# Unused products in two waits of TensorE, and a different order for the first and last expert

### What is the reference?

```python
h = rms_norm(x, norm_attn)             # first thing: mean of squares, then x scaled and transposed
p = h @ w_in                           # one combined projection
...
x = x + merged @ w_out
# experts: top 4 of 32 for each token
logits = rms_norm(x) @ w_router + b_router
top_val, top_e = lax.top_k(logits, 4); probs = softmax(top_val)
for e in range(32):                    # each over the tokens that chose e
    gu = xe @ w_gu[e] + b_gu[e]        # (1024, 2048) weights: 8 MB
    gate, up = split(gu); gate = min(gate, 7); up = clip(up, -7, 7)
    glu = gate * sigmoid(1.702 * gate)
    y += prob * (((up + 1) * glu) @ w_dn[e] + b_dn[e])   # (1024, 1024) weights: 4 MB
return rms_norm(x + y), caches, states
```

### What does the change do?

It has three parts. TensorE gets products of the identity with a matrix of ones, whose result nobody reads: 28 in its first wait, 4 and 5 around the first transposition of tokens, 6 ahead of gate and up of expert 1. The transposition of the activations of expert 0 moves from ahead of gate and up of expert 1 to behind that stage's second chunk. The last call of `expert` no longer gathers and transposes tokens; it keeps the bias products, and raises the two semaphores itself. Beside these, a square root of ScalarE ahead of the router moves in front of the wait that it stood behind.

```diff
--- before.py
+++ after.py
@@ -1030,11 +1030,11 @@
 
 
             for m in range(KD):
+                if m == KD - 1:
+                    link(act.activation(ssq[:, 7:8], ssq[:, 6:7], ACT.Sqrt))
                 act.wait_ge(S("x1_ready"), m + 1)
                 if m >= 2:
                     act.wait_ge(S("ss_step"), m - 1)
-                if m == KD - 1:
-                    link(act.activation(ssq[:, 7:8], ssq[:, 6:7], ACT.Sqrt))
                 signal(act.activation(sq[:, m % 2, :], acc[:, m, :], ACT.Square), "sq_ready")
             act.wait_ge(S("ss_step"), KD)
             link(act.activation(rinv[:, 0:2], bank[4][:, 0:2], ACT.Sqrt, bias=eps[:, :], scale=1.0 / D))
@@ -1105,9 +1105,15 @@
                 return pe.transpose(out, in_, ident[0:m, 0:m])
 
 
+            def keep_busy(at, n):
+
+                for _ in range(n):
+                    mm(bank[at][:, 0:P], ident[:, :], ones[:, :])
+
             pe.wait_ge(S("ident_ready"), 1)
             pe.wait_ge(S("svec_loaded"), 64)
             tr(bank[7][:, 0:72], svec[0:72, :], 72).then_inc(S("sv_ps"), 1)
+            keep_busy(0, 28)
             pe.wait_ge(*after("x_diag", 3))
             pe.wait_ge(*after("sv_ready", 1))
             for k in range(KD):
@@ -1772,6 +1778,15 @@
 
             half_rows = (slice(0, SLOTS), slice(SLOTS, P))
 
+            def biases(v):
+
+                pe.wait_ge(S("brow_loaded"), v * 32 + 32)
+                for gu in range(2):
+                    r = slice(32 + 32 * gu, 33 + 32 * gu)
+                    for hf in range(2):
+                        last = mm(bank[2 + gu][half_rows[hf], :], ones[r, 0:SLOTS], brow[r, hf * HALF:(hf + 1) * HALF], False, False)
+                last.then_inc(S("bias_ps"), 1)
+
             def gather(g, v=None):
 
                 pe.wait_ge(S("Sg_ready"), g + 1)
@@ -1782,12 +1797,7 @@
                     last = mm(bank[0][half_rows[hf], :], Sg[0:NS, 2, :], h2[0:NS, 2, hf * HALF:(hf + 1) * HALF], False, True)
                 last.then_inc(S("xg_ps"), 1)
                 if v is not None:
-                    pe.wait_ge(S("brow_loaded"), v * 32 + 32)
-                    for gu in range(2):
-                        r = slice(32 + 32 * gu, 33 + 32 * gu)
-                        for hf in range(2):
-                            last = mm(bank[2 + gu][half_rows[hf], :], ones[r, 0:SLOTS], brow[r, hf * HALF:(hf + 1) * HALF], False, False)
-                    last.then_inc(S("bias_ps"), 1)
+                    biases(v)
 
             def transpose_tokens(g):
 
@@ -1871,26 +1881,50 @@
                 v0, g0, q4 = pe.snap(q * NE), pe.snap(q * (NE + 1)), pe.snap(q * 4)
                 pe.wait_ge(*after("h2_ready", 3))
                 gather(g0)
+                keep_busy(6, 4)
                 pe.wait_ge(*after("passes_known", 1))
                 passes_now = pe.value_load(npass[0:1, 0:1], min_val=1, max_val=MAX_PASSES)
                 pe.reg_mov(passes, passes_now)
                 transpose_tokens(g0)
+                keep_busy(6, 5)
                 gate_up(v0, g0, {1: lambda: down_biases(0), 3: lambda: down_biases(1),
                                  6: lambda: (pe.wait_ge(S("bd_added"), q4 + 4), gather(g0 + 1, v0))})
                 transpose_tokens(g0 + 1)
 
-                def expert(v, g, home, turns):
-                    transpose_act(v)
+                def expert(v, g, home, turns, last=False, first=False):
+                    if first:
+                        keep_busy(6, 6)
+                        pe.wait_ge(S("gate_clipped"), v + 1)
+                        pe.wait_ge(S("up_clipped"), v + 1)
+                    else:
+                        transpose_act(v)
+
+                    def next_tokens():
+                        if last:
+                            biases(v + 1)
+                            pe.wait_ge(S("Sg_ready"), g + 3)
+                            pe.sem_inc(S("xg_ps"), 1)
+                        else:
+                            gather(g + 2, v + 1)
+
                     gate_up(v + 1, g + 1,
-                            {1: lambda: spread(v), 5: lambda: (pe.wait_ge(S("y_added"), v * 4 + 4), transpose_choice(v)),
-                             6: lambda: gather(g + 2, v + 1)})
-                    transpose_tokens(g + 2)
+                            {1: lambda: (transpose_act(v) if first else None, spread(v)), 5: lambda: (pe.wait_ge(S("y_added"), v * 4 + 4), transpose_choice(v)),
+                             6: next_tokens})
+                    if last:
+                        pe.wait_ge(S("xgs_ready"), g + 3)
+                        pe.wait_ge(S("xgT_ready"), g + 3)
+                        pe.sem_inc(S("xgT_ps"), 1)
+                    else:
+                        transpose_tokens(g + 2)
                     down(v, home, turns)
 
-                with pe.Fori(0, NE // 2 - 1) as e2:
+                for u in range(2):
+                    expert(pe.snap(q * NE + u), pe.snap(q * (NE + 1) + u), u, pe.snap(q * (NE // 2) + 1), first=u == 0)
+                with pe.Fori(0, NE // 2 - 2) as e2:
                     for u in range(2):
-                        expert(pe.snap(q * NE + e2 * 2 + u), pe.snap(q * (NE + 1) + e2 * 2 + u), u, pe.snap(q * (NE // 2) + e2 + 1))
-                expert(pe.snap(q * NE + (NE - 2)), pe.snap(q * (NE + 1) + (NE - 2)), 0, pe.snap(q * (NE // 2) + NE // 2))
+                        expert(pe.snap(q * NE + e2 * 2 + (u + 2)), pe.snap(q * (NE + 1) + e2 * 2 + (u + 2)), u,
+                               pe.snap(q * (NE // 2) + e2 + 2))
+                expert(pe.snap(q * NE + (NE - 2)), pe.snap(q * (NE + 1) + (NE - 2)), 0, pe.snap(q * (NE // 2) + NE // 2), True)
                 last_v = v0 + (NE - 1)
                 transpose_act(last_v)
                 spread(last_v)
```

### Where does the old version spend its time?

One profiled execution on the slowest core, in us unless ns is written; L12 is line 12 of the kernel. 1 busy time (PEld: TensorE's weight loads), 2 busy tenths in 40 slices (PEclk: granted clock), 3 DMA queues, 4 the chain that ended last, 5 costly groups with the idle time before them and its releaser, 6 DMA issues.

```text
span 1542.7 us, 23953 instructions
## 1 busy us (share of the span) xinstructions
PE 1472.7 (95%) x8820; PEld 724.0 (47%) x8820; DVE 518.8 (34%) x1128; ACT 248.8 (16%) x533; POOL 138.6 (9%) x247
## 2 busy tenths in 40 slices
PE   6999999999999999999999999999999999999997
PEld 5666766676888673333333333333333333332323
DVE  1196875523643332222222222212122222221213
ACT  3123554201011121110110100110011011011002
POOL 5200441320221200000000000000000000000000
PEclk9999999999999999999999999999999999999999
DMA  9544554564114568999999999999999999999993
GB/s 268 200 164 163 159 163 144 185 172 141 57 44 155 183 263 341 406 417 417 419 418 416 418 419 417 416 418 419 416 418 420 417 418 418 416 417 419 417 415 149
DMA packets 113485, 483.70 MB, mean 314 GB/s; under 512 B 16037, under 2 KB 20749, under 8 KB 80648
## 3 DMA queue, kind: packets, MB, share of 16 engines
q1 hardware_dynamic: 97744, 450.58, 73.2%
q0 software_dynamic: 9664, 27.24, 6.1%
q10 hardware_dynamic: 6016, 5.07, 1.1%
HBM read 478.86 MB, written 4.08 MB: 313 GB/s over the span
## 4 chain that ended last, share of the span: by engine, by line
PE 61%; DMA 17%; SPq 15%; DVE 4%; issue 2%; ACT 1%; ACTq 0%; DVEq 0%
PE bank L1102 56%; DMA arena<-in_w_gate_up_dram 13%; SPq L497 7%; SPq L480 6%; PE bank L1105 4%; DMA arena<-in_w_down_dram 3%; SPq L486 1%; DVE arena L2088 1%; DVE arena L2080 0%; DMA arena<-in_x_sample_dram 0%; DVE arena L2555 0%; ACT arena L752 0%; DVE arena L2290 0%; DVE arena L2010 0%; DVE top L2009 0%
## 5 line engine op out<-in xcount | busy, mean ns | idle before, releaser
L1102 PE MATMUL bank<-arena 128*64 128x512 f32 (+11 forms) x7570 | 1345.9, 455 | 50.9 <-DMA arena<-in_w_gate_up_dram 27.3
L1102 PEld LDWEIGHTS bank<-arena 128*64 128x64 f32 (+7 forms) x7570 | 614.2, 150 | 688.8 <-issue 511.2
L2509 DVE TENSOR_TENSOR arena<-arena,bank 128x528 f32<-128x528 f32 x128 | 81.5, 698 | 328.4 <-PE bank L1102 328.4
L1105 PEld LDWEIGHTS bank<-ident,arena 128*128 128x128 f32 (+6 forms) x760 | 83.8, 140 | 109.9 <-issue 92.7
L1105 PE MATMUL bank<-ident,arena 128*128 128x128 f32 (+6 forms) x760 | 122.7, 283 | 11.1 <-POOLq L588 5.9
L1056 ACT ACTIVATE arena<-bank 128x512 f32<-128x512 f32 x33 | 19.7, 597 | 594.2 <-PE bank L1102 594.1
L2495 DVE TENSOR_SCALAR arena<-bank 128x512 f32<-128x512 f32 x32 | 22.1, 692 | 198.3 <-PE bank L1102 198.3
L2490 DVE COPY arena<-bank 128x264 f32<-128x264 f32 x32 | 13.9, 433 | 163.8 <-PE bank L1105 163.8
L1073 ACT ACTIVATE arena<-bank 128x512 f32<-128x512 f32 x32 | 19.1, 597 | 199.0 <-PE bank L1102 199.0
L642 POOL DMA_DIRECT2D arena<-in_cache_k_dram x64 | 34.5, 540 | 51.3 <-issue 50.1
L1102 PE MATMUL bank<-arena,ones 1*64 1x512 f32 (+2 forms) x262 | 35.6, 604 | 0.0
(11 more groups left out here) (334 smaller groups left out, 591.8 us busy)
## 6 DMA issues: line engine op xcount, KB each, us to landing
arena<-in_w_gate_up_dram SPq DMA_DIRECT2D x256, 1024.0 KB, 19.8
arena<-in_w_down_dram SPq DMA_DIRECT2D x128, 1024.0 KB, 23.4
arena<-in_w_in_dram SPq DMA_DIRECT2D x12, 2048.0 KB, 9.3
arena<-in_cache_k_dram POOLq DMA_DIRECT2D x64, 128.0 KB, 2.3
arena<-in_cache_v_dram POOLq DMA_DIRECT2D x40, 128.0 KB, 3.0
arena<-in_w_mem_kv_dram SPq DMA_DIRECT2D x2, 2048.0 KB, 8.2
arena<-in_cache_mem_k_dram POOLq DMA_DIRECT2D x8, 512.0 KB, 6.4
arena<-in_w_branch_dram SPq DMA_DIRECT2D x2, 2048.0 KB, 9.3
```

Of the source, the lines that this page charges most:

```text
L1102: return pe.matmul(out, lhsT, rhs, start=start, stop=stop, **kw)
L1105: return pe.transpose(out, in_, ident[0:m, 0:m])
L2509: ve.tensor_tensor(at, at, both(SPREAD_AT[c]), ALU.add).then_inc(S("y_added"), 1)
```

### How long did it take before?

| | |
|---|---|
| median of 3 runs | 1544.27 us |
| the profiled execution's own time | 1544.28 us |
| its span in the trace | 1542.7 us |
| TensorE busy | 1472.7 us (95%) |
| VectorE busy | 518.8 us (34%) |
| ScalarE busy | 248.8 us (16%) |
| GpSimd busy | 138.6 us (9%) |
| moved by DMA | 483.70 MB, mean 314 GB/s |
| TensorE busy from 32 to 565 us | 521.04 of 533.00 us |

### What happened to the run time?

The edit saved 0.61% of the run time.

| | before | after |
|---|---|---|
| median of 4 runs | 1544.19 us | 1535.80 us (1535.25 to 1536.27) |
| ratio | | 0.9939, 95% interval 0.9928 to 0.9951 |
| the profiled execution's own time | 1544.28 us | 1535.87 us |
| its span | 1542.7 us | 1534.3 us |
| first product of a projection | 32.20 us | 26.75 us |

The time fell by 8.4 us. T0 is a good cut: SyncE issues these loads when TensorE has done the last product of the projection ahead of the router. Ahead of it TensorE sets the pace, behind it the weight stream. Between the two profiled executions the gain is 6.25 us up to T0 and 2.1 us behind it.

A forecast was written before the change was run, and what follows sets the result against it. TensorE was taken to set the pace to about 565 us, the weight stream once the experts run. Front 5, experts 0 and 1 3.5, last expert 0, square root 0.2: 8.7 us saved, so 1535.6 us, range 1531.5 to 1541.5.

The forecast's parts named there:

- 5 us remain: Front: 28 unused products in TensorE's first wait make the token transposes behind them run fast; net 5 us saved.
- the forecast of 3 to 4 us: Front: the 28 products begin slow and turn fast after some 3 to 4 us.
- The forecast's own figures, 2 us later and 6.4 us shorter: Front: products end near 15 us instead of 13; token transposes take about 7 us instead of 13.4.
- The strongest way to the other side: Front: half speed until about 29 us regardless; 6.5 us lost, 3.7 won back, 1547.1 us; slower was given 0.05.
- the term of 3.5 us: Experts 0 and 1: both holes in the weight stream close, and the end moves by as much, 3.5 us.
- both holes in the weight stream: Experts 0 and 1: half-speed TensorE releases the first chunk late, so the stream stands still twice, 1.7 and 1.8 us.
- Last expert: 0: Last expert: TensorE waits for the last down chunk, so dropping the gather only lengthens that wait; 0 saved.
- Square root: 0.2: ScalarE's square root ahead of the router, moved earlier: 0.2 us saved.

### Why was the prediction right, and where its terms were off?

**The main cause is TensorE's speed in the first 30 us, and it was forecast.** The prediction said that TensorE starts at half speed although the trace grants full clock, that 28 unused products end this early, and that 5 us remain. They do: with these products added alone, the kernel took 1538.5 us against 1544.5, a ratio of 0.9963 (0.9949 to 0.9978) or 5.7 us, of 8.4 us in all. In the trace the same 128x128 product takes 426 ns up to 9.3 us and 280 ns from 9.4 us on, and one starts 0.213 and then 0.112 us behind the other, which answers to the levels of 1.2 and 2.4 GHz. The speed turned 3.3 us behind the first product; the forecast of 3 to 4 us rested on no row of the kernel before.

The products end at 13.9 us, 0.9 later than the wait they fill (forecast: 15 us). Scaling and transposing the tokens then takes 7.6 us instead of 13.4 (forecast: 7), the same for the memory 3.8 us instead of 5.3, and the wait ahead of the first projection is 0.9 us longer. The first projection begins 5.45 us earlier (forecast: 5). The forecast's own figures, 2 us later and 6.4 us shorter, make 4.4; the memory's 1.4 us and the longer wait are not named in it.

The Trainium skill, page "TensorE: Matmul & The Clock Gate", Part 1, says of this engine: "the default state is throttled, and activity releases the throttle." The trace agrees for the dense products, with 426 ns at the start and 280 ns later; thin products in their place left the engine at half speed (461 ns for a token product). The same part of the Trainium skill's page warns that the recorded clock events have been seen to be unreliable; here the profile of the kernel before shows a granted clock of 1.00 for the first 30 us, while instruction times show half speed.

**TensorE carries the gain to the experts, with something on top by chance.** The prediction let the 5 us pass unchanged to 565 us. Measured there: 6.25 us. The other 0.8 us come from half-speed stretches of 3.4 us in code that the change does not touch: the one that the kernel before had near 258 us was gone in the changed one, and one near 392 us was new. Before, then after (the columns: length, busy times, clock granted, DMA share, GB/s):

```profile
256.00:264.00 8.00, 8.00 (x53) 6.83 (x52) 4.19 (x15) 1.12 (x4) 0.31 (x1) 0.79 0.83 316
```

```profile
252.00:260.00 8.00, 8.00 (x45) 6.66 (x46) 6.04 (x15) 2.37 (x8) 0.00 (x0) 1.00 0.60 228
...
390.00:398.00 8.00, 7.85 (x160) 7.11 (x158) 5.83 (x10) 0.00 (x0) 3.08 (x3) 0.79 0.36 145
```

From the first projection to the first expert loads it is 531.6 us in the traced execution with one such stretch on the way, 532.2 to 533.0 in three with two, and 534.0 in four with three; the one near 258 us cost more than the one near 392 us. With the 28 products at the front the stretch near 258 us stood in two of four traced executions, so its absence in the changed kernel is chance.

The first projection began at 32.0 to 32.7 us in three traced executions without dense products at the front, and at 26.6 to 26.9 us in four with all 28: 5.6 us by the means, which is what the front is worth. The first expert loads lay at 565.2, 566.0 and 566.7 us, and at 559.0, 559.3, 560.6 and 560.7 us: 6.1 us by the means, with the stretches' chance in it.

**The strongest way to the other side was named rightly and did not happen.** It said that the engine might stay slow until 29 us whatever it does, which would cost 2.8 us. It stays slow if it is given the wrong work: with 16 products of 8x8 in the same wait TensorE was occupied without a gap, and yet the token products took 461 ns, the first projection began at 32.7 us and the kernel took 1543.5 us. What was given to the engine decided, not the time that passed.

**Experts 0 and 1: the mechanism was right, the term of 3.5 us too large.** The prediction said that both holes in the weight stream (1.7 and 1.8 us) would close. The time from the first expert loads to the end fell by 2.1 us, from 977.5 to 975.3. The DMA share of the first 60 us of it rose from 0.90 to 0.94, which is 2.4 us; had the holes closed, it would have been 3.5. Over all traces that time is 977.5 and 976.9 us in two executions with the transposition in its old place and 974.7 to 976.5 us in six with it behind the second chunk, so one pair alone is good to about 1 us. With everything but the products at the front, the kernel took 1543.6 us against 1544.5, ratio 0.9996 (0.9987 to 1.0005): by the times the experts' part is not clear of nothing.

Gate and up of expert 0, the same 82 instructions on TensorE before and after:

```profile
579.51 17.54 PE L1102 MATMUL bank<-arena 128*64 128x512 f32 x82 [0.78 <-ACT arena L1061]
```

```profile
573.60 16.14 PE L1102 MATMUL bank<-arena 128*64 128x512 f32 x82
```

Three things made the term too large:

- Half speed at the first chunk cost 1.4 us (17.54 against 16.14), where the forecast had 1.7.
- The unused products are not free. With 9 of them around the first transposition, TensorE reaches its first weight chunk 5.51 us behind the start of the gather instead of 5.08, so 0.4 of the 1.4 us is paid back, and the first group of eight loads begins only 1.1 us sooner.
- The moved transposition comes back behind the second chunk. The second group of eight begins 3.2 us sooner, but TensorE then transposes, waits 0.87 us for ScalarE, and spreads, before it releases the third chunk. The eight issues take 19.75 us instead of 18.22.

The products and the moved transposition could be told apart. With the products beside the experts taken out the step from the first to the second group of loads was the same 20.64 us, against 23.85 before, so this gain is the transposition's. Without them a half-speed stretch stood at the first chunk of expert 0, and the loads began 1.0 us later; yet in an execution of the old order without any of them no such stretch came, and the first eight loads began 16.3 us behind the first expert loads, sooner than the 16.6 with the products. Those nine products guard against something that does not always happen, and by the times (1537.5 us without, intervals overlapping) their worth is not shown.

**Last expert: 0 was right.** TensorE waits for the last down chunk there in every trace, and from that chunk to the end it is 29.35 us after, 29.37 before, and 29.3 with the gather put back. That kernel took 1537.2 us, 1.4 more than the changed one, but its profiled execution lost time well ahead of the gather: 1.7 us up to the first expert loads, and 1.2 us by which the weight stream did less in the 64 us behind them.

**Square root: 0.2 was forecast.** The transposes behind the router begin 2.39 us behind the first expert loads instead of 2.49: 0.1 us.

The sum came out closer than its terms, and that is in part luck: up to the first expert loads the gain was 1.2 us more than the forecast of 5, 0.8 of it by chance, and behind them 1.4 less than 3.5.

### What carries over to other kernels?

Compare the mean time of one and the same product at the start of a kernel and later in it: a share of busy time, and even the clock that the profile shows as granted, can hide that TensorE runs at half speed. If it sits in a wait before such a stretch, filling that wait with dense products whose result nobody reads can pay well in a kernel that TensorE then bounds; 8x8 products in the same wait gave nothing here. The number matters: 28 products, which ended 0.8 to 1.7 us behind the wait, brought the full speed in all four traces, while with 14, which ended 1.1 us ahead of it in the one trace, the ten runs spread from 1535.5 to 1544.3 us. Where a load stream bounds the rest, a faster stage ahead of it is worth only the standstill that it takes out of the stream; follow the buffer releases one by one, since work that is moved behind the first release can hold back the third.

### What did the runs show of the hardware that was not expected?

- The moment at which the speed turned differed between executions with the same 28 products: 3.3 us behind the first of them in the changed kernel, 3.1 to 5.0 us in the three others. With 14 products it turned after 5.3 us, 0.6 us ahead of their end.
- 7.0 us of 8x8 products and 13.4 us of token products behind them, with no gap, left TensorE at 1.2 GHz; it rose only among the memory products that followed, near 30 us.
- Once at full speed, a wait of 1.11 us at the front and one of 1.43 us ahead of expert 1 did not bring it down; after other waits of like size (0.70 and 0.78 us, with short transposes between them) it fell in some executions and not in others.
- Stretches of 3.4 us at half speed came and went in code that was the same in all kernels, near 258, 360 and 392 us. The stretch near 258 us stood in code in which the engine was busy throughout (8.00 of 8.00 us). The kernel before spread over 6.8 us in 23 runs on one chip.
